# Transfers of vectors, x rows and gate weights spread behind the w_up groups of a decoder layer's first block

## What was changed

Ahead of the first block SyncE now issues two groups of w_up instead of one, and bdn behind them instead of ahead. The x tiles of block 1 follow, one each, behind the next groups; bpg comes behind the next one, and g2 and b2 come later, each behind a group of w_down. bpg has a semaphore of its own, and VectorE waits for it and for g2 and b2 where each is first read. GpSimd issues the p rows after the fourth output tile of the up projection and Wpg after the eighth, where both went out as soon as the gate projections had ended, Wpg first.

```diff
-        ld_bv, ld_bdn, ld_wub2 = sem("ld_bv"), sem("ld_bdn"), sem("ld_wub2")
+        ld_bv, ld_bdn, ld_bpg, ld_wub2 = sem("ld_bv"), sem("ld_bdn"), sem("ld_bpg"), sem("ld_wub2")
...
             sp.wait_ge(pe_done, at("pe", "a", 7, 4))
-            sp.dma_start(out=bdn, in_=dr["bc_bdn"]).then_inc(ld_bdn, 16)
             gi = 0
...
             load_group()
-            sp.dma_start(out=bpg, in_=dr["bc_bpg"]).then_inc(ld_ln2, 16)
-            sp.dma_start(out=g2, in_=dr["bc_g2"]).then_inc(ld_ln2, 16)
-            sp.dma_start(out=b2, in_=dr["bc_b2"]).then_inc(ld_ln2, 16)
-            for c in range(4):
-                load_x(1, c)
+            load_group()
+            sp.dma_start(out=bdn, in_=dr["bc_bdn"]).then_inc(ld_bdn, 16)
...
                     if gi < len(GROUPS):
                         load_group()
+
+                    if bi == 0 and 1 <= cg <= 4:
+                        load_x(1, cg - 1)
+                    elif bi == 0 and cg == 5:
+                        sp.dma_start(out=bpg, in_=dr["bc_bpg"]).then_inc(ld_bpg, 16)
+                    elif bi == 0 and cg == 8:
+                        sp.dma_start(out=g2, in_=dr["bc_g2"]).then_inc(ld_ln2, 16)
+                    elif bi == 0 and cg == 9:
+                        sp.dma_start(out=b2, in_=dr["bc_b2"]).then_inc(ld_ln2, 16)
...
-            g.wait_ge(pe_done, at("pe", "a", 7, 4))
+            g.wait_ge(pe_done, at("pe", "up", 0, 3, 0))
+            load_p(0)
+            g.wait_ge(pe_done, at("pe", "up", 0, 7, 0))
             load(Wpg, "w_pg", 0, ld_wpg)
-            load_p(0)
...
+                    if (bi, c) == (0, 0):
+                        v.wait_ge(ld_ln2, 32)
                     tt(x, x, g2[0:p, :], ALU.mult)
...
+                if (bi, h, c) == (0, 0, 0):
+                    v.wait_ge(ld_bpg, 16)
                 v.wait_ge(pe_done, at("pe", "pg", bi, h, c))
...
             x1T_out(0)
-            v.wait_ge(ld_ln2, 48)
             for bi in range(4):
```

## What the kernel has to compute

```python
def decoder_layer(x, p, ...):
    ...                                    # z = x @ w_in + b_in, the two mixers, the gates
    merged = (jax.nn.sigmoid(gate_a) * (y_a @ w_branch_a)
              + jax.nn.sigmoid(gate_b) * (y_b @ w_branch_b))
    mix = merged @ w_out + b_out
    x1 = layer_norm(DN_ALPHA * x + mix, ln1_g, ln1_b)
    ff = jnp.square(jax.nn.relu(x1 @ w_up + b_up)) @ w_down + b_down
    ple = jax.nn.sigmoid(x1 @ w_ple_gate + b_ple_gate) * (p @ w_ple)
    x2 = layer_norm(DN_ALPHA * x1 + ff + ple, ln2_g, ln2_b)
    return x2, hT_re, hT_im, v_b
```

## Baseline

| | |
|---|---|
| time, median of 3 runs | 1152.54 us (1150.51 to 1181.9) |
| the profiled execution's own time | 1152.48 us |
| its span, slowest core (core 5) | 1150.9 us (cores: 1137.7 to 1150.9) |
| TensorE matmul busy | 976.7 us, 85% |
| VectorE busy | 733.9 us, 64% |
| ScalarE / GpSimd busy | 290.3 / 123.8 us |
| mean granted TensorE clock of the cores | 0.929 to 0.939 |
| DMA | 129.64 MB, mean 113 GB/s |
| TensorE idle for the ring's w_up loads | 23.9 us in all |

### Profiler output for the unedited kernel

The page is one execution under the profiler, slowest core; times in us unless marked ns, Lnnn a source line. Parts: engine busy times, 40 slices in busy tenths (PEclk is TensorE's granted clock), DMA queues, the critical chain, the costliest instruction groups (busy, mean ns, idle before and its releaser), DMA issues.

```text
span 1150.9 us, 17920 instructions; the slowest of 8 cores (1137.7 to 1150.9 us)
## 1 busy us (share of the span) xinstructions
PE 976.7 (85%) x5746; PEld 489.6 (43%) x5746; DVE 733.9 (64%) x1143; ACT 290.3 (25%) x440; POOL 123.8 (11%) x169
## 2 busy tenths in 40 slices
PE   1499936766799999847999999999989999899991
PEld 0244513333445544623444443444434445674440
DVE  7888887657265466804586477874677855850448
ACT  0253542432452212212300133001331002440100
POOL 9004430000000000000010010100100000100003
PEclk9799966878899999967999999999999999999996
DMA  9958999950354700095423448243583333553211
GB/s 154 164 70 93 111 110 111 133 84 5 75 101 71 168 1 1 4 229 184 152 74 111 119 148 268 73 135 99 148 246 105 104 110 100 165 157 112 96 40 75
DMA packets 98560, 129.64 MB, mean 113 GB/s; under 512 B 7011, under 2 KB 88803, under 8 KB 97958
## 3 DMA queue, kind: packets, MB, share of 16 engines
q1 hardware_dynamic: 79894, 91.71, 25.8%
q0 software_dynamic: 18576, 36.78, 25.0%
HBM read 154.38 MB, written 25.54 MB: 156 GB/s over the span
## 4 chain that ended last, share of the span: by engine, by line
PE 60%; DVE 23%; issue 6%; DMA 5%; SPq 3%; ACT 2%; DVEq 1%; POOL 0%; ACTq 0%; POOLq 0%
PE psa L1355 37%; PE psb L1355 22%; DVE strm L548 4%; DMA ring<-sc_w_up 4%; DVE hid L548 3%; DVE k L548 3%; SPq L358 2%; DVE lst L574 1%; DVE dd L554 1%; DVE strm L554 1%; DVE psa L558 1%; DVE vb L548 1%; DMA yT<-yS 1%; DVE dd L558 1%; DVE strm L558 1%
## 5 line engine op out<-in xcount | busy, mean ns | idle before, releaser
L1355 PE MATMUL psa<-x1T,ring 128*128 128x512 bf16 (+1 forms) x1280 | 237.4, 344 | 30.6 <-DMA ring<-sc_w_up 23.9
L1355 PE MATMUL psb<-ring,hid 128*128 128x512 bf16 x1024 | 229.4, 379 | 0.0
L1355 PEld LDWEIGHTS psa<-x1T,ring 128*128 128x128 bf16 x1280 | 122.1, 98 | 145.4 <-issue 54.4
L548 DVE TENSOR_TENSOR hid<-rl 128x512 bf16<-128x512 f32 (+1 forms) x160 | 94.2, 589 | 93.1 <-ACT rl L1138 58.5
L1355 PEld LDWEIGHTS psb<-ring,hid 128*128 128x128 bf16 x1024 | 99.2, 98 | 118.6 <-issue 1.7
L1138 ACT ACTIVATE rl<-psa,cst 128x512 f32<-128x512 f32 (+1 forms) x160 | 97.1, 607 | 174.9 <-PE psa L1355 116.4
L1138 ACT ACTIVATE pgt<-pgt 128x512 f32<-128x512 f32 (+1 forms) x34 | 21.5, 631 | 310.1 <-DVE pgt L548 310.1
L1138 ACT ACTIVATE sig<-psa,bhalf 128x512 f32<-128x512 f32 (+1 forms) x100 | 60.4, 606 | 144.2 <-PE psa L1355 131.4
L548 DVE TENSOR_TENSOR pgt<-psa,bpg 128x512 f32<-128x512 f32 (+1 forms) x34 | 23.5, 691 | 89.7 <-PE psa L1355 88.9
L1355 PE MATMUL psa<-xJ,Wub 128*128 128x512 bf16 (+1 forms) x160 | 41.5, 424 | 39.2 <-DMA xJ<-xT 28.5
L1355 PE MATMUL psa<-xJ,Wgb 128*128 128x512 bf16 (+1 forms) x320 | 66.5, 354 | 9.4 <-DVE vb L548 9.4
(11 more groups left out here) (197 smaller groups left out, 1179.2 us busy)
## 6 DMA issues: line engine op xcount, KB each, us to landing
ring<-sc_w_up SPq DMA_DIRECT2D x128, 256.0 KB, 4.5
ring<-sc_w_down SPq DMA_DIRECT2D x128, 256.0 KB, 3.8
sc_w_up<-w_up POOLq DMA_DIRECT2D x8, 1024.0 KB, 41.6
sc_w_down<-w_down POOLq DMA_DIRECT2D x16, 512.0 KB, 39.6
strm<-x_tok SPq DMA_DIRECT2D x16, 512.0 KB, 9.5
o_y<-strm SPq DMA_DIRECT2D x16, 512.0 KB, 3.6
xJ<-xT POOLq DMA_DIRECT2D x3, 1024.0 KB, 25.1
Wgb<-w_in POOLq DMA_DIRECT2D x2, 1024.0 KB, 37.3
```

The costliest lines, as they stand in the source:

```text
L548: dve(v.tensor_tensor(out=out, in0=a, in1=b, op=op).then_inc(dve_done, 1))
L1355: return t.matmul(out, lhsT=lhsT, rhs=rhs, start=start, stop=stop, **kw)
```

## On the chip

The kernel now needs 1.1% less time.

The kernel became faster by 1.1%: the ratio of its time to the kernel before is 0.9894, 95% interval 0.9876 to 0.9912. By that ratio, 1152.5 us become 1140.3 us. The middle of all four of its times is 1149.77 us, just above the prediction's range, because two executions, of 1159.75 and 1162.53 us, had a whole die at a lower granted clock; such executions are left out of every ratio and comparison here, and the other two took 1139.41 and 1139.79 us. The profiled execution took 1139.41 us, with a span of 1137.9 us on its slowest core, core 1 (before: 1150.9, core 5).

A forecast was written before the change was run, and what follows sets the result against it. The prediction took TensorE's wait for its first weights in block 0, with the DMA share at 1.00 and more, as the limit where the change acts: 1152.5 - 17 + 5 = 1140.5 us, predicted as 1140 us, range 1132 to 1149.

The forecast's parts named there:

- 17 us gained where TensorE waited for its first weights: Block 0's up projection: two groups took 30.8 us against 13.5 undisturbed; most of the 17 us difference was to go.
- 5 us given back by a later shortage: Later w_up groups, with x tiles and Wpg beside them: 9 us late, less the ring's lead and yielding, taken as 5.
- two groups had run before 525.53 us: Block 0's up projection: the third of eight weight groups starts at 525.53 us, so 64 matmuls took 30.8 us.
- Wpg at 2 MB in 30 us, 70 GB/s out of about 235: Wpg, started at the eighth tile, lands in about 30 us and takes 70 GB/s, leaving about 165.
- 9 us late: At about 165 GB/s a group takes 9.1 us; over about four groups that is 9 us late.
- the ring's lead: Some 3 us by which the ring is ahead (6.8 less 4.3), taken off the 9 us late.
- Wpg yielding: The 9 us late would be less again if Wpg yields; no separate size given.
- the shortage would spread over four groups: Later in block 0's up projection, about four groups together 9 us late, taken as 5 us after deductions.
- a gain here reach the end in full: Matmuls from here to the end of block 0's down projection follow on TensorE, so a gain should reach the end.

## Afterwards

### Why the prediction was right in its sum by luck, and wrong in its terms

The prediction was 1140 us: 17 us gained where TensorE waited for its first weights, 5 us given back by a later shortage. The ratio gives 1140.3 us, so the direction and the net sum held. Both terms failed: each was 7 to 8 us too small on core 5, and that they made up for each other was luck.

**What caused the gain.** It is the order of SyncE's transfers. With that order and Wpg as early as before the kernel took 0.987 of the time of before (0.9844 to 0.9897), as much as the whole change (0.9894, 0.9876 to 0.9912). With the late Wpg and SyncE's old order one run, without an interval, took 1151.42 us, inside the 1149.3 to 1153.4 us of the kernel before beside it. Sending the second group ahead of the vectors and x tiles, with nothing else of the order changed, gave 0.9938 (0.9917 to 0.9958), about half; the rest goes to bdn's place and the spreading, which no run parts. VectorE's new waits alone gave 1.0016. In the old order bdn stood ahead of the first group and 3.5 MB of vectors and x tiles ahead of the second; TensorE waited 8.4 us in the first group and 10.3 in the second (medians of the cores), and in the changed kernel in neither, on any core.

**The cost at the start: 24 us on core 5, not 17.** The prediction said that two groups had run before 525.53 us. That was the step that failed: the row of core 5 that starts there counts 224 matmuls up to w_out, seven groups of eight, so only 32 had run, 6.9 us of work in 30.8 us. The whole up projection took 81.7 us on core 5; without any wait for weights it takes 57.8 us, measured with Wpg sent behind the last w_up tile. The difference is 23.9 us: 20.5 us of waiting for the ring, and a rest of 3.4 us that goes with matmuls at a lower granted clock. After the idle of 515-525 us, the five microseconds from 525 us on ran at a granted clock of 0.50, that is 1.2 GHz:

```profile
520.00:525.00 5.00, 0.00 (x0) 0.00 (x0) 0.52 (x1) 0.00 (x0) 0.00 (x0) 0.50 0.97 305
525.00:530.00 5.00, 4.47 (x11) 1.49 (x12) 0.00 (x0) 0.69 (x1) 0.00 (x0) 0.50 0.60 204
530.00:535.00 5.00, 5.00 (x22) 2.16 (x21) 1.94 (x3) 1.38 (x2) 0.00 (x0) 0.92 0.02 7
```

(Kernel before, core 5; the columns are start and end, length, busy time of the five engines, clock, DMA share, GB/s.) There 11 matmuls were made in five microseconds where an undisturbed stretch has 25.

**What was given back: 13 us, not 5.** The changed kernel's up projection took 71.0 us on core 5, 13.2 above the undisturbed 57.8: 11.1 us of waits and a rest of 2.1 that goes with a lower clock behind them, for which the prediction's 5 us had no part. The prediction reckoned Wpg at 2 MB in 30 us, 70 GB/s out of about 235, so 30% of the DMA, which leaves 165 GB/s for the ring and x tiles; from the 9 us late that this gave it then took off about 4 us for the ring's lead and for Wpg yielding. The step that failed is that DMA time was counted by the bytes that arrive, and no yielding showed. From 513 to 537 us, while Wpg was in flight in the changed kernel, the queues of core 5 (packets, MB, share of 16 engines) were:

```profile
q0 software_dynamic: 1040, 2.10, 56.9%
q1 hardware_dynamic: 2146, 2.68, 43.7%
```

Wpg is 2.10 MB of bf16 cast from 4.2 MB of float32. It took 57% of the engines' time for 44% of the bytes. Per MB it took 0.569 x 24 / 2.10 = 6.5 us of all sixteen engines, and SyncE's transfers 0.437 x 24 / 2.68 = 3.9 us. The ring and the x tiles were left 2.68 MB in 24 us, 112 GB/s instead of 165, where 1.57 MB in 6.9 us, 228 GB/s, were wanted. That neither share above crowds the other out is in line with it. But the rows count 1040 packets against 2146, not one for one, so no trace here shows the turns themselves.

**Which of the two transfers starved the ring.** It was Wpg. With Wpg behind the last w_up tile and the x tiles where the change put them, the waits for the ring were gone but for about 1 us on three cores (57.2 us in the middle of the cores from the first w_up matmul to w_out against 70.8, ratio 0.980). With Wpg late and no x tile beside it, the ring got 76 GB/s on one core and ran dry all the same, with waits of 2.5 and 5.8 us. The prediction blamed both and forecast that the shortage would spread over four groups at some 2 us each; it fell on the fourth and fifth, 9.5 us at the fifth alone on core 5.

**Why moving Wpg gave nothing.** Its transfer needs 20 to 30 us and costs TensorE about the same wherever it runs beside the ring in the up projection: from the first w_up matmul to w_out 68 to 70 us with Wpg early, 70.8 with Wpg at the eighth tile. Only behind the up projection, where w_out of the next block reads no ring for 13 of Wpg's 20 us, did it cost nothing that TensorE waited for.

**The path to the end.** The prediction let a gain here reach the end in full. On core 5, 10.1 us of earlier finish at the first w_down were 14.0 at the end; nothing was lost on the way, and 2.6 us of the extra came by block 2's w_down, where the trace before has a ring wait of 2.35 us and the trace after has none. The prediction had no term for this. After 600 us each core of the kernel before waited for the ring, 0.8 to 3.8 us, and none of the changed kernel did. In the middle of the cores the sum is 22.5 us gained at the start (79.7 less 57.2), 13.6 given back (70.8 less 57.2), 2.3 gained after 600 us, and 1.0 lost by a later start: 10.2 us, where the middle of the cores' spans fell from 1145.0 to 1134.6 us.

### What to carry to other kernels

On a queue that works in order, put first what is needed first, and only then the large transfers that nothing waits for soon; here that was worth 1.1% with no instruction removed. When a bulk transfer is moved, look for a stretch in which the engine in question reads nothing from DMA: moved from the start of the up projection to its eighth tile it cost about the same, and behind the up projection it made that stretch 13.6 us shorter (ratio 0.980 against 0.989, though the two intervals, to 0.988 and from 0.9876, just meet). Count how many matmuls ran before a gap from the rows' own counts before pricing the gap, and price a casting transfer by the share of DMA engine time its queue takes, not by the bytes that land. And look at the later blocks: the loads sent one group further ahead took away small waits there too.

### What the runs showed of the hardware that was not expected

- A float32 to bf16 transfer on GpSimd's queue took 6.5 us of all DMA engines per MB landed, against 3.9 for bf16 and float32 transfers without a cast on SyncE's queue (same 24 us of the changed kernel, core 5). It took 6.7 with only the ring beside it (SyncE's old order, core 1) and 6.3 behind the up projection (Wpg behind w_up, core 5, 552 to 572 us: 66.4% for 2.10 MB). I can't say how much of it is the doubled source bytes and how much the queue; that was not tried.
- SyncE's share of DMA time beside that transfer was not fixed: 43.7% with ring and x tiles in flight (changed kernel, core 5), 27.8% with the ring alone (late Wpg in SyncE's old order, core 1). How much of the second is that fewer loads were outstanding was not parted.
- Which group waits differs by core within one execution: in the changed kernel the fourth group waited 11.6 us on core 2 and the fifth 10.4 us on core 0, with a sum of 9 to 12 us for the two groups on all cores but one, which waited 7.0 us.
